# A hybrid transformer trunk on one core: norm roots in the PSUM bank, pooling sums and four gate blocks' low parts on another engine

**Profile.** How to read it: one execution, slowest core, us unless ns; L and a number is a source line. 1 busy time by engine, 2 the same in 40 slices (tenths; PEclk the granted TensorE clock), 3 DMA queues, 4 the chain that set the end, 5 groups by cost and what they waited for, 6 DMA issues and landing times.

```text
span 1922.2 us, 26266 instructions
## 1 busy us (share of the span) xinstructions
PE 1793.4 (93%) x9882; PEld 1538.3 (80%) x9882; DVE 1459.0 (76%) x1379; ACT 1150.6 (60%) x1000; POOL 392.9 (20%) x170
## 2 busy tenths in 40 slices
PE   7778999999896698899999999999999999999997
PEld 7767798999896688788787887887878878788785
DVE  6987364561488837788888888888888888888886
ACT  5224534443332352667777777777777777777775
POOL 2433414778144350010010000100101001010010
PEclk8988999999998898899999999999999999999998
DMA  6422344555442233899999999999999999999994
GB/s 212 149 85 88 117 147 128 163 170 181 148 146 88 88 128 138 329 364 370 353 378 342 364 381 351 376 351 369 379 346 369 363 356 378 351 364 369 367 376 176
DMA packets 144253, 514.12 MB, mean 267 GB/s; under 512 B 8208, under 2 KB 81984, under 8 KB 95424
## 3 DMA queue, kind: packets, MB, share of 16 engines
q1 hardware_dynamic: 140208, 498.80, 70.1%
q0 software_dynamic: 3984, 14.45, 2.7%
HBM read 505.34 MB, written 7.88 MB: 267 GB/s over the span
## 4 chain that ended last, share of the span: by engine, by line
PE 75%; DVE 14%; ACT 6%; issue 4%; POOL 1%; DMA 0%; ACTq 0%; DVEq 0%; POOLq 0%
PE bank L1046 51%; PE bank L799 15%; DVE cy L1415 4%; PE bank L1000 3%; PE bank L1091 1%; DVE qkT L1461 1%; ACT w_hi L1299 1%; DVE w_lo L1351 1%; ACT w_hi L1145 1%; DVE rstd L1459 1%; DVE w_lo L1675 1%; DVE gates L1557 1%; PE bank L909 1%; ACT L1307 1%; ACT L1299 1%
## 5 line engine op out<-in xcount | busy, mean ns | idle before, releaser
L1675 DVE TENSOR_TENSOR w_lo<-raw,w_hi 128x2048 fp32r<-128x2048 f32 x381 | 870.1, 2291 | 148.5 <-ACT w_hi L1299 146.8
L1299 ACT ACTIVATE w_hi<-raw 128x2048 fp32r<-128x2048 f32 x378 | 725.0, 1921 | 228.5 <-PE bank L1046 228.4
L1046 PE MATMUL bank<-w_hi,xg_hi 128*128 128x512 f32 x1008 | 405.7, 402 | 8.6 <-DVE w_lo L1675 7.4
L1046 PE MATMUL bank<-w_hi,xg_lo 128*128 128x512 f32 x1008 | 399.5, 396 | 0.0
L799 PE MATMUL bank<-hn_hi,w_hi 128*128 128x272 f32 (+1 forms) x1152 | 347.6, 302 | 34.8 <-DVE gates L1487 12.4
L799 PE MATMUL bank<-hn_lo,w_hi 128*128 128x272 f32 (+1 forms) x1152 | 337.7, 293 | 0.0
L799 PE MATMUL bank<-hn_hi,w_lo 128*128 128x272 f32 (+1 forms) x1152 | 337.6, 293 | 0.0
L692 POOL TENSOR_TENSOR w_lo<-raw,w_hi 128x2048 fp32r<-128x2048 f32 (+1 forms) x61 | 276.9, 4553 | 265.7 <-ACT w_hi L1145 265.7
L1046 PE MATMUL bank<-w_lo,xg_hi 128*128 128x512 f32 x1008 | 277.1, 397 | 0.0
L799 PEld LDWEIGHTS bank<-hn_hi,w_hi 128*128 128x128 f32 x1152 | 224.3, 195 | 43.6 <-issue 21.3
L765 POOL TENSOR_TENSOR held<-spare 128x1 f32<-128x1 f32 x18 | 26.9, 1495 | 1052.0 <-ACT ytok L1321 538.5
(11 more groups left out here) (268 smaller groups left out, 1866.7 us busy)
## 6 DMA issues: line engine op xcount, KB each, us to landing
raw<-in_w_e SPq DMA_DIRECT2D x381, 1024.0 KB, 7.0
raw<-in_w_in SPq DMA_DIRECT2D x42, 1024.0 KB, 5.1
raw<-in_w_ff_gate SPq DMA_DIRECT2D x11, 1024.0 KB, 5.3
raw<-in_w_ff_up SPq DMA_DIRECT2D x11, 1024.0 KB, 5.3
raw<-in_w_ff_down SPq DMA_DIRECT2D x10, 1024.0 KB, 4.9
raw<-in_w_out SPq DMA_DIRECT2D x8, 1024.0 KB, 4.8
raw<-in_w_attn_o SPq DMA_DIRECT2D x4, 1024.0 KB, 5.0
fbm<-f_rows POOLq DMA_DIRECT2D x2, 1088.0 KB, 6.7
```

What stands on the lines that cost most here:

```text
L1046: mm = nc.tensor.matmul(bank[:, :], lhs, w[:, k, c:c + BANK], start=(first and n == 0), stop=(last and n == total - 1))
L1299: a_(w_hi[:, b % SPLIT, :], raw[:, b % RAW, :], ACT.Copy).then_inc(hi_ready, 1)
L1675: v.tensor_tensor(w_lo[:, b % SPLIT, :], raw[:, b % RAW, :], w_hi[:, b % SPLIT, :].bitcast(F32), ALU.subtract).then_inc(lo_ready, 1)
```

**Starting point.**

| what | before |
|---|---|
| median time / profiled execution / its span | 1924.73 / 1924.11 / 1922.2 us |
| PE, DVE, ACT, POOL busy over the span | 1793.4, 1459.0, 1150.6, 392.9 us |
| PE and DVE busy in 48.0 to 83.5 us (q, k, v of layer 0) | 35.5 and 35.0 of 35.5 us |
| PE and DVE busy in 83.5 to 107.0 us (end of the taps, v transposed) | 5.5 and 21.6 of 23.5 us, PE clock 0.64 |
| PE and DVE busy in 107.0 to 161.0 us (gate tiles, norms of q and k) | 41.0 and 45.7 of 54.0 us, PE clock 0.87 |
| PE busy in 161.0 to 230.0 us (head loop) | 69.0 of 69.0 us |
| L1415 DVE taps: 120 of them, min / median / max | 479 / 483 / 15635 ns |
| L1461 DVE product of q, k: 16, mean | 2834 ns |
| L1454 DVE scale of a mean square: 16, mean | 428 ns |
| L1158 ACT table load ahead of a norm's root: 3, mean | 1283 ns |

**Computes.**

```python
for l in range(2):                       # D = 1024, 16 meta tokens + 256 tokens = 272 columns
    z = rms_norm(h, norm_mix[l]) @ w_in[l] + b_in[l]     # q | k | v | forget | conv | pool | gates
    q, k = rms_norm(q per head, q_norm[l]), rms_norm(k per head, k_norm[l])
    y_att = forgetting_attention(q, k, v, cumsum(log_sigmoid(forget))) @ w_attn_o[l]
    u = depthwise_conv(a * sigmoid(g), conv_w[l])        # 31 taps
    y_conv = silu(layer_norm(u)) @ w_conv_o[l]
    pm = causal_multiscale_pool(p) - p                   # trailing means over 2, 4, 8, 16
    y_pool = (per-group linear of pm * pool_scale) @ w_pool_o[l]
    h = h + (sum of sigmoid(gate_b) * y_b) @ w_out[l]
    h = h + (swiglu if l == 0 else top-2-of-8 expert swiglu)(rms_norm(h, norm_ffn[l]))
# rms_norm(x, g) = x * rsqrt(mean(x * x) + eps) * g
```

**Patch.** Seven things change. The low parts of gate blocks 0 to 3 of each layer are made on VectorE. The pooling sums and their scaling move from GpSimd to VectorE, right after the pool tiles are drained. ScalarE takes the root of each norm in the PSUM bank itself, with scale and bias (a small tile `eps`). The reciprocal is taken in place in the bank. The products read the bank, and the bank is released by the last of them. The last two products of q and k are no longer put off into the head loop. A one-column root runs on ScalarE before the squares of each norm.

```diff
-    on_vector = [b[0][0] in SHORT or b[0][0] == "conv" or b[0] == ("ff_gate", 1) for b in blocks]
+    on_vector = [b[0][0] in SHORT or b[0][0] == "conv" or b[0] == ("ff_gate", 1)
+                 or b[0][0] == "gate" and b[0][2] < 4 for b in blocks]
...
-    QK_LATE = 2
...
             def root(n):
-                wait_taken(act_e, (("norm", 0), ("norm", "ffn"), ("norm", 1))[n])
-                a_(rms[:, 0, :], rms[:, 0, :], ACT.Sqrt).then_inc(root_ready, 1)
+                bank = ready_unit(act_e, NORMS[n])
+                a_(bank[:, 0:L], bank[:, 0:L], ACT.Sqrt, bias=eps[:, 0:1], scale=1.0 / D).then_inc(root_ready, 1)
 
             def squares(n):
+                if n == 0:
+                    act_e.wait_ge(zeroed, BANKS + 5)
+                a_(root_warm[:, :], eps[:, 0:1], ACT.Sqrt)
...
                     split.before(("qk_ms", l, i))
-                    wait_taken(act_e, ("qk_ms", l, i))
-                    a_(silu[:, n % 2, :], rms[:, n % 2, :], ACT.Sqrt).then_inc(qk_root, 1)
+                    bank = ready_unit(act_e, ("qk_ms", l, i))
+                    a_(bank[:, 0:L], bank[:, 0:L], ACT.Sqrt, bias=eps[:, 0:1], scale=1.0 / HD).then_inc(qk_root, 1)
...
+                steps.did(v.memset(psa[:, :, 0:PAD_P], 0.0))
+                steps.did(v.memset(psb[:, :, 0:PAD_P], 0.0))
+                wait_taken(dve, ("pool", l, PT_ - 1))
+
+                def shifted(dst, src, n, tiles):
+                    steps.settle()
+                    steps.did(v.tensor_tensor(dst[:, tiles, PAD_P:], src[:, tiles, PAD_P:], src[:, tiles, PAD_P - n:PAD_P + L - n], ALU.add))
+
+                shifted(psa, ppad, 1, slice(0, 2))
...
+                for c in range(PT_):
+                    v.tensor_tensor(poolo[:, c, :], poolo[:, c, :], ppad[:, c, PAD_P:], ALU.subtract).then_inc(pool_mix, 1)
...
-                def mean_square(n):
-                    bank = ready_unit(dve, ("qk_ms", l, QK[n]))
-                    frees(("qk_ms", l, QK[n]), v.tensor_scalar(rms[:, n % 2, :], bank[:, 0:L], 1.0 / HD, EPS_RMS, ALU.mult, ALU.add))
+                steps.settle()
 
                 def norm_qk(n):
                     i = QK[n]
                     dve.wait_ge(qk_root, l * 2 * QT + n + 1)
-                    steps.did(v.reciprocal(rstd[:, n % 2, :], silu[:, n % 2, :]))
+                    bank = psum[unit["qk_ms", l, i] % BANKS]
+                    steps.did(v.reciprocal(bank[:, 0:L], bank[:, 0:L]))
                     steps.settle()
-                    v.scalar_tensor_tensor(qkT[:, i, :], qkT[:, i, :], qgain[:, i // QT:i // QT + 1], rstd[:, n % 2, :],
-                                           ALU.mult, ALU.mult).then_inc(qk_ready, 1)
+                    frees(("qk_ms", l, i), v.scalar_tensor_tensor(qkT[:, i, :], qkT[:, i, :], qgain[:, i // QT:i // QT + 1], bank[:, 0:L],
+                                                                  ALU.mult, ALU.mult))
...
                     for i in QK_AFTER[g]:
-                        mean_square(QK.index(i))
-                        if QK.index(i) < 2 * QT - QK_LATE:
-                            norm_qk(QK.index(i))
+                        norm_qk(QK.index(i))
...
-                    if h < QK_LATE:
-                        norm_qk(2 * QT - QK_LATE + h)
```

More of the change, by code:

```diff
@@ L266, in trunk_program @@
         qgain = sb("qgain", [P, 2])
+        eps = sb("eps", [P, 2])
+        root_warm = sb("root_warm", [P, 1])
         nmax = sb("nmax", [P, 2, 3])
@@ L347, in trunk_program @@
         rms = at("mixers", "rms", [P, 2, L])
-        rstd = at("mixers", "rstd", [P, 2, L])
         silu = at("mixers", "silu", [P, 2, L])
@@ L396, in trunk_program @@
         consts = sem("consts_built")
-        pool_step = sem("pool_step")
         dve_step = sem("dve_step")
@@ L411, in trunk_program @@
         qk_root = sem("qk_root")
-        qk_ready = sem("qk_ready")
         fg_log = sem("forget_log")
@@ L664, in _ @@
         def _(pool):
-            steps = Steps(pool, pool_step)
             pool.memset(ident[:, :], 0.0).then_inc(consts, 1)
@@ L697, in _ @@
             for l in range(DEPTH):
[L699 to L730, removed]
                 split.before(("frow", l))
@@ L749, in _ @@
             wait_taken(pool, ("out", DEPTH - 1, KD - 1))
-            steps.settle()
             pool.memset(xrow[:, :], 0.0).then_inc(rows_zeroed, 1)
@@ L825, in _ @@
                     pe.wait_ge(consts, 12)
-                    pe.wait_ge(zeroed, BANKS + 3)
+                    pe.wait_ge(zeroed, BANKS + 5)
                     pe.wait_ge(s_rest, 16)
@@ L904, in scores @@
                     bank = free_unit(pe, ("s", l, h))
-                    pe.wait_ge(qk_ready, l * 2 * QT + 2 * (h // 2 + 1))
+                    wait_taken(pe, ("qk_ms", l, QK[2 * (h // 2) + 1]))
                     for j in score_tiles(l):
@@ L1147, in _ @@
             split = Splitter(high_part)
+            NORMS = (("norm", 0), ("norm", "ffn"), ("norm", 1))
             def high_normed(n):
                 for kt in range(KD):
-                    act_e.wait_ge(hn_raw, n * KD + kt + 1)
+                    if kt < KD - 1:
+                        act_e.wait_ge(hn_raw, n * (KD - 1) + kt + 1)
+                    else:
+                        wait_taken(act_e, NORMS[n])
                     a_(hn_hi[:, kt, :], hn[:, kt, :], ACT.Copy).then_inc(hn_high, 1)
             def root(n):
-                split.before((("norm", 0), ("norm", "ffn"), ("norm", 1))[n])
-                wait_taken(act_e, (("norm", 0), ("norm", "ffn"), ("norm", 1))[n])
-                a_(rms[:, 0, :], rms[:, 0, :], ACT.Sqrt).then_inc(root_ready, 1)
+                split.before(NORMS[n])
+                bank = ready_unit(act_e, NORMS[n])
+                a_(bank[:, 0:L], bank[:, 0:L], ACT.Sqrt, bias=eps[:, 0:1], scale=1.0 / D).then_inc(root_ready, 1)
             def squares(n):
+                if n == 0:
+                    act_e.wait_ge(zeroed, BANKS + 5)
+                a_(root_warm[:, :], eps[:, 0:1], ACT.Sqrt)
                 for kt in range(KD):
@@ L1197, in layer_normed @@
                     split.before(("var", l))
-                    wait_taken(act_e, ("var", l))
-                    a_(rms[:, 1, :], rms[:, 1, :], ACT.Sqrt).then_inc(ln_root, 1)
+                    bank = ready_unit(act_e, ("var", l))
+                    a_(bank[:, 0:L], bank[:, 0:L], ACT.Sqrt, bias=eps[:, 1:2]).then_inc(ln_root, 1)
                     for c in range(CT):
-                        act_e.wait_ge(ln_scaled, l * CT + c + 1)
+                        if c < CT - 1:
+                            act_e.wait_ge(ln_scaled, l * (CT - 1) + c + 1)
+                        else:
+                            wait_taken(act_e, ("var", l))
                         for dst in (conv_hi, csq):
@@ L1338, in _ @@
             v.memset(fg[:, :], 0.0).then_inc(zeroed, 1)
+            v.memset(eps[:, 0:1], EPS_RMS).then_inc(zeroed, 1)
+            v.memset(eps[:, 1:2], EPS_LN).then_inc(zeroed, 1)
             steps.did(v.memset(head_ones[:, :], 0.0))
@@ L1356, in norm @@
             def norm(name, n, l, gain):
-                bank = ready_unit(dve, name)
-                frees(name, v.tensor_scalar(rms[:, 0, :], bank[:, 0:L], 1.0 / D, EPS_RMS, ALU.mult, ALU.add))
+                bank = psum[unit[name] % BANKS]
                 dve.wait_ge(root_ready, n + 1)
-                steps.did(v.reciprocal(rstd[:, 0, :], rms[:, 0, :]))
+                steps.did(v.reciprocal(bank[:, 0:L], bank[:, 0:L]))
                 steps.settle()
@@ L1368, in norm @@
                     if kt < KD:
-                        v.scalar_tensor_tensor(hn[:, kt, :], hT[:, kt, :], pcol(l, gain + kt), rstd[:, 0, :], ALU.mult, ALU.mult)\
-                         .then_inc(hn_raw, 1)
+                        ins = v.scalar_tensor_tensor(hn[:, kt, :], hT[:, kt, :], pcol(l, gain + kt), bank[:, 0:L], ALU.mult, ALU.mult)
+                        if kt < KD - 1:
+                            ins.then_inc(hn_raw, 1)
+                        else:
+                            frees(name, ins)
                     if kt > 0:
@@ L1396, in _ @@
                     frees(("pool", l, i), v.tensor_scalar(ppad[:, i, PAD_P:], bank[:, 0:L], pcol(l, C_POOL + i), None, ALU.add))
+                steps.did(v.memset(psa[:, :, 0:PAD_P], 0.0))
[5 more added lines that the diff above has]
+                shifted(psa, ppad, 1, slice(0, 2))
+                shifted(psb, psa, 2, slice(0, 2))
+                shifted(psa, psb, 4, slice(1, 2))
+                shifted(psb, psa, 8, slice(1, 2))
+                steps.settle()
+                if l == 0:
+                    dve.wait_ge(rcnt_ready, 1)
+                for g in range(GROUPS):
+                    b, c, w = GW * (g % 2), g // 2, 2 ** (g + 1)
+                    total = (psa, psb)[g % 2]
+                    steps.did(v.tensor_scalar(poolo[b:b + GW, c, PAD_P:], total[b:b + GW, c, 2 * PAD_P:], 1.0 / w, None, ALU.mult))
```

(22 more changed lines are left out.)

**Outcome.** The kernel now needs 2.8% less time.

| | before | after |
|---|---|---|
| median time | 1924.36 us (1922.55 to 1925.85, 4 runs) | 1869.34 us (1868.84 to 1870.29, 4 runs) |
| span of the profiled execution | 1922.2 us | 1867.3 us |
| DVE / POOL busy over the span | 1459.0 / 392.9 us | 1411.1 / 336.5 us |
| mean granted PE clock | 0.964 | 0.977 |

The ratio is 0.9718, with a 95% interval of 0.9705 to 0.9730: 55 us faster.

The account below looks back on a forecast made before the run. VectorE, held largely by GpSimd, was taken to set the pace in both layers' mixers while TensorE idles. Twice (9 + 14) is 46, plus about 3 for block norms: 1924.7 - 49 = 1876 us, range 1864 to 1890.

Parts of the forecast that it names:

- The tap stage: Convolution taps up to the layer norm's mean, per layer: stall removed less low parts and pooling, net 9 us.
- The main cause: Mixers of both layers: VectorE operations with two SBUF inputs stand still while GpSimd holds the memory port.
- 15.1 of freeze: Convolution taps, per layer: 15.1 us of VectorE stall beside GpSimd's low parts goes.
- two low parts (4.6): End of the taps, per layer: VectorE takes on two low parts at 2.28 us before v is drained, costing 4.6.
- a rest of pooling (1.5): Pooling on VectorE, per layer: estimated 5 us, mostly hidden by a wait for the forget gates, 1.5 left.
- The gate stage: Mean to first attention scores, per layer: stalls of 15 us and about 6 over seven norms, less costs; 14 us taken.
- held by TensorE's own work: Gate stage: TensorE was busy 41 of 54 us at clock 0.87, so little more than 14 can be won.
- The block norms: Three block norms lose the scaling and a table load on the path, about 3 us more.
- The head loop, the dense feed-forward and the experts, where TensorE is full, should not move: These three stages, outside the changed mixer stages: no change in time, as TensorE is full there.
- The forecast of 1876: Whole kernel: 1924.7 less 49 gives 1876 us, range 1864 to 1890, chance of faster 0.95.
- The way to no gain: Mixers: stalls settle on other VectorE work, with about 19 us more per layer; near 1935 us; chance of slower 0.03.

**Why the prediction was right, and which of its steps missed.**

A low part is what is left of a block of weights after its rounded high part is subtracted, mostly one operation of 128 x 2048 on VectorE or GpSimd. The tap stage is the end of the convolution taps up to the mean of the layer norm; the gate stage runs from there to the first attention scores and holds the norms of q and k.

**The main cause.** VectorE operations with two SBUF inputs stood still while GpSimd computed on SBUF: the convolution taps, and the products that apply the norms of q and k. The change took both out of its way. With only the reciprocal put back into SBUF, so that the product has two SBUF inputs again, the kernel took 1886.9 us in place of 1869.3. With the low parts of four gate blocks back on GpSimd it took 1889.4. Either alone on the kernel before won 34.6 us (norms in the bank; some 3.8 of it belong to two small tiles, see below) and 15.4 us (low parts moved) of the 55. The Trainium skill, page "SBUF — State Buffer", section "SBUF: two separate sides", describes the pair of ports that VectorE and GpSimd share as an exclusive lock, which also a VectorE operation with two SBUF inputs takes against a GpSimd operation that reads SBUF. The traces agree: 0.50 us for a product with one PSUM input beside a running low part, up to 4.86 us with two SBUF inputs. One tap stood longer still, 15.63 us, through several GpSimd operations in a row.

**The tap stage** was forecast at 9 us per layer: 15.1 of freeze less two low parts (4.6) and a rest of pooling (1.5). It gave 10.3 in layer 0 and 11.1 in layer 1. Two terms were mis-sized. The freeze gave 13.4 us and not 15.1: the group of six taps went from 17.7 to 4.3 us, 1.8 more than when alone, beside mask selections that GpSimd makes until 86.4 us. The pooling sums take 5.1 us on VectorE (40.16 to 45.3), as estimated, but cost nothing: the first tile of q is drained at 48.51 us against 48.49, since VectorE had been idle there. Taking them off GpSimd even won 1.2 us: until 53.4 us they had slowed the first taps (3.13 us for six, now 2.56), and the third tile of q is drained at 54.52 us in place of 55.73. So 13.4 - 4.6 + 1.2 = 10.0 of the 10.3.

**The gate stage** was forecast at 14 us per layer, held by TensorE's own work. It gave 13.7 in layer 0 and 13.6 in layer 1. TensorE was busy 41 of 54 us at a granted clock of 0.87, and is now busy 38 of 40 at 1.00, so it left little more to win. With the reciprocal put back into SBUF alone, the stage of layer 0 took 42.9 us, against 49.2 before and 35.5 in the whole change. The operand's place is thus 7.4 of the 13.7; the other 6.3 come with fewer steps on VectorE and with the number and timing of GpSimd's low parts, which no run separates.

**The block norms** were forecast at 3 us for the three. The norm of layer 1 gave 1.4: the lead grew from 21.9 to 23.3 us across it, as ScalarE's table load of 1.28 us was no longer behind the sum and VectorE's scaling was gone. At the feed-forward norm the lead grew by 0.4, from 23.7 to 24.1. The first norm gave nothing (its product starts at 14.83 against 14.71): its table load had not been on the path, and the squares now wait for the constants.

**"The head loop, the dense feed-forward and the experts, where TensorE is full, should not move"** is the step that missed, in each of the three.

The head loop of layer 1 won about 3 us; that of layer 0, where TensorE was busy 69.0 of 69.0 us, won 0.3. Before, two products of q and k ran inside each loop, one of them frozen (4.07 us in layer 1). From the scores of the first head to those of the fifth, layer 1 took 28.5 to 28.9 us in the three kernels that have these late products, and 25.4 in the changed kernel, in the one with the low parts back on GpSimd and in the one that has only the norms in the bank. With the reciprocal put back into SBUF it took 27.6 us although no late product is left, so the late products may not be all of it.

The down projection gave 2.2 us back, and the early root that is to take a table load off the norm's path accounts for most of it. It stands on ScalarE just ahead of two high parts of this stage. ScalarE and GpSimd before, then after:
```profile
437.45 3.71 ACT L1145 ACTIVATE w_hi<-raw 128x2048 fp32r<-128x2048 f32 x2
439.43 16.15 POOL L692 TENSOR_TENSOR w_lo<-raw,w_hi 128x2048 fp32r<-128x2048 f32 x4 [3.00 <-ACT w_hi L1145]
```
```profile
413.43 1.28 ACT L1130 ACT_TABLE_LOAD   x1
414.73 0.20 ACT L1130 ACTIVATE root_warm<-eps 128x1 f32<-128x1 f32 x1
414.84 3.70 ACT L1107 ACTIVATE w_hi<-raw 128x2048 fp32r<-128x2048 f32 x2
416.81 16.12 POOL L689 TENSOR_TENSOR w_lo<-raw,w_hi 128x2048 fp32r<-128x2048 f32 x4 [4.51 <-ACT w_hi L1107]
```
GpSimd waits 1.5 us longer for the high part, and TensorE then waits 1.4 us for the low part, which it did not before. From the last part of the hidden rows to the first residual drained, the three kernels without the early root took 25.7 to 25.9 us, the four with it 27.2 to 27.4. So about what was won at the norm of layer 1 was paid here. No run leaves out the early root alone.

The experts won 3.7 us. Two tiles, together 12 bytes on each partition, added ahead of the large buffers, made one pass 123.49 us in place of 123.89, and these tiles alone, never used, took the kernel before from 1924.4 to 1920.6.

The forecast of 1876 was 7 us too high, and that it came so near is in part luck, as errors of both signs met. More than forecast came from the tap stages (3.4), the head loops (3.4) and the experts (3.7); less from the norms (1.3) and the gate stages (0.7), and 2.2 were lost in the down projection and 0.6 in layer 0's output projections.

**The way to no gain**, that the stalls would settle on other VectorE work, was real as a mechanism but hardly came: 1.8 us stayed on the taps beside the mask selections, and in the changed kernel GpSimd's next low parts run from 116.0 to 125.3 us, when VectorE works on PSUM operands.

**What to carry to other kernels.**

When an elementwise operation on VectorE is far longer than its twins of the same shape, look at what GpSimd does in the same microseconds, before looking at semaphores. Then move one of the two inputs into PSUM, let the GpSimd work run where VectorE reads PSUM, or give it to VectorE; a low part that cost GpSimd 4.6 us cost VectorE 2.3. A table load moved ahead of its use has to stand where its engine is idle; here it only moved its 1.4 us to another stage. Compare stage by stage, by the start of one instruction in both traces, also in stages that the change does not touch: a few bytes of new tiles can move a tight loop by 0.3%.

**What the runs showed of the hardware that was not expected.**

- One tap stood for 15.63 us (83.45 to 99.08), through the end of a mask selection and three GpSimd low parts of about 4.5 us in a row. Yet with the reciprocal put back into SBUF a product that met two low parts in a row got through at their boundary (119.20 to 121.75). What decides between the two was not tried. This is the tap, in the kernel before:
```profile
83.45 15.63 DVE L1415 SCALAR_TENSOR_TENSOR cy<-upad,given,cy 128x272 f32<-128x272 f32 x1
```
- The reciprocal of 128 x 272 takes the same time from SBUF and in the PSUM bank: 1.85 and 1.86 us, and the product with one PSUM input 0.50 us as with none.
- Twelve bytes per partition of unused tiles made a pass of the experts' loop 0.4 us shorter, 3.6 us over nine passes, with the same instructions. Which buffer's place matters, and by what mechanism, stays open.
